# The modulation's product from its eighth chunk on by TensorE, and sigmoid gates written as tanh

### What is the reference?

```python
def hybrid_mixer(u, ...):
    ...
    y_a = y_a.reshape(B, S, A_WIDTH) @ w_branch_a
    ...
    y_b = y_b.reshape(B, S, B_WIDTH) @ w_branch_b
    mg = jax.nn.sigmoid(mgate.astype(jnp.float32)).reshape(B, S, 2, D_MODEL).astype(u.dtype)
    return (mg[:, :, 0] * y_a + mg[:, :, 1] * y_b) @ w_out

def second_block(x, c, w_ada, b_ada, ...):
    c_act = jax.nn.silu(c)
    for l in range(DEPTH):
        mod = c_act @ w_ada[l] + b_ada[l]
        sh1, sc1, gt1, sh2, sc2, gt2 = jnp.split(mod, 6, axis=-1)
        h = _modulate(_rmsnorm(x, g_mix[l]), sh1, sc1)
        x = x + gt1[:, None, :] * _mixer(h, ...)
        h = _modulate(_rmsnorm(x, g_ffn[l]), sh2, sc2)
        a = jnp.square(jax.nn.relu(jnp.einsum('bsd,df->bsf', h, w_ff1[l])))
        x = x + gt2[:, None, :] * jnp.einsum('bsf,fd->bsd', a, w_ff2[l])
    return _rmsnorm(x, g_final)
```

### Which lines change?

From its eighth chunk on (index 7) the modulation's product is made by TensorE: a part is four blocks of 128 rows, and each block's matmul has a column of `c_act`, repeated 32 times, as its stationary operand and writes its own 32 rows of one bank. VectorE gathers each part into `ada_acc` with a factor of 1/32, and the sum over partitions by ones stays. The loads of these chunks move in the order of weights, and those of chunks 10 and 11 come earlier. The gates are written as tanh of half the argument plus one, at their eviction by ScalarE; the missing factor 0.5 goes into the residual sum after `w_out`. VectorE gates the first branch from its bank, where before ScalarE copied it and GpSimd multiplied.

```diff
+        W.split("down0", io["w_down"][0], 0, BANK, before={**with_ada(6, 0, 4), **with_ada(6, 1, 12)})
+        W.split("down1", io["w_down"][0], BANK, BANK, before=with_ada(7, 0, 20))
...
+        in2 = {"q2": (0, BANK, {**with_ada(7, 1, 0), **with_ada(8, 0, 4)}), "gu0": (4 * MW, GU // 2, None),
+               "k2": (MW, BANK, with_ada(8, 1)), "v2": (2 * MW, BANK, with_ada(9, 0, 0)),
+               "gu1": (4 * MW + GU // 2, GU // 2, None), "o2": (3 * MW, BANK, with_ada(9, 1))}
...
+            W.split(f"w_out2_{i}", io["w_out_2"][0], i * BANK, BANK, starts=(4, 0), before=with_ada(10, i, 4 - 4 * i))
...
+            W.split(f"ff1_{i}", io["w_ff1_2"][0], i * BANK, BANK, before={**with_ada(11, 0, 0), **with_ada(11, 1, 4)} if i == 0 else None)
...
+            def ada_part(i, part):
+                slab, = W.chunks[f"ada{i}_{part}"]
+                key = ("ada_part", i, part)
+                bank = fill_next(key, "aux")
+                pe.wait_ge(*landed(slab))
+                for k in range(4):
+                    rows = slice(k * CPAD, (k + 1) * CPAD)
+                    at = 4 * part + k
+                    last = te.matmul(bank.ap[rows, :], c_act[:, at:at + 1].to_broadcast([P, CPAD]), W.view(slab)[:, k, :],
+                                     start=True, stop=True, tile_position=(0, rows.start), skip_group_check=True)
+                last.then_inc(ada_products, 1)
...
             turn_mix2(0, 0)
             turn_mix2(0, 1)
+            ada_part(7, 0)
             chunk = products("q2", uT_h, uT_l, mix2_inputs, pairs[0])
             advance(chunk, 3)
+            ada_part(7, 1)
+            ada_part(8, 0)
             turn_mix2(1, 0)
...
             chunk = products("k2", uT_h, uT_l, mix2_inputs, pairs[0])
             advance(chunk, 5)
+            ada_part(8, 1)
...
+            ada_part(9, 0)
             bank = fill_next("gate_cols", "aux")
...
+            ada_part(9, 1)
             numerators(7)
...
             chunk = products("w_out2_0", uT_h, uT_l, out2_inputs, pairs[0])
             advance(chunk, 1)
+            ada_part(10, 0)
             turn_gated(0)
...
             turn_ffn2(0, 0)
             turn_ffn2(0, 1)
+            ada_part(10, 1)
...
                 if i == 0:
                     advance(chunk, 3)
+                    ada_part(11, 0)
                     turn_ffn2(1, 0)
                     advance(chunk, 1)
                     turn_ffn2(1, 1)
+                    ada_part(11, 1)
...
-                            sc.activation(mg[:, t, half(i)], fills[key].ap[:, :], ACT.Copy,
-                                          scale=rms_x[t]).then_inc(fills[key].emptied, 1)
+                            act.wait_ge(half_scales, t + 1)
+                            sc.activation(mg[:, t, half(i)], fills[key].ap[:, :], ACT.Tanh,
+                                          scale=half_rms_x[t]).then_inc(fills[key].emptied, 1)
...
-            merge_sigmoids(0, 0)
-            merge_sigmoids(0, 1)
...
+            def first_gated(i, t):
+                f = fills[f"branch_a{i}", t]
+                full((f"branch_a{i}", t))
+                taken((f"mg{i}", t))
+                v.scalar_tensor_tensor(xn[:, t, half(i)], mg[:, t, half(i)], 1.0, f.ap[:, :], ALU.add,
+                                       ALU.mult).then_inc(f.emptied, 1)
...
-                v.tensor_tensor(gate, f.ap[:, :], gate, ALU.mult).then_inc(f.emptied, 1)
+                v.scalar_tensor_tensor(gate, gate, 1.0, f.ap[:, :], ALU.add, ALU.mult).then_inc(f.emptied, 1)
...
+            def ada_gather(i, part):
+                f, sums = fills["ada_part", i, part], ada_acc[:, i % 2, :]
...
+                v.scalar_tensor_tensor(sums, f.ap[:, :], 1.0 / CPAD, sums, ALU.mult, ALU.add).then_inc(f.emptied, 1)
...
-            ada_row(8, 0)
-            ada_row(8, 1)
...
+            ada_gather(7, 1)
+            ada_gather(8, 0)
```

More of the change, by code:

```diff
@@ L298, in build @@
         x_sums, rms_x = [columns(2) for _ in range(NT)], [columns(1) for _ in range(NT)]
+        half_rms_x = [columns(1) for _ in range(NT)]
         sub_sums = [columns(4) for _ in range(NT)]
@@ L338, in build @@
             W.split(f"up{i}", io["w_up"][0], c0, n, before=with_ada(i + 1, 1) if n == BANK else None)
-        for i in range(2):
[L340 to L348, removed]
+        W.split("down0", io["w_down"][0], 0, BANK, before={**with_ada(6, 0, 4), **with_ada(6, 1, 12)})
+        W.split("down1", io["w_down"][0], BANK, BANK, before=with_ada(7, 0, 20))
+        GU = NG2 + MW
+        in2 = {"q2": (0, BANK, {**with_ada(7, 1, 0), **with_ada(8, 0, 4)}), "gu0": (4 * MW, GU // 2, None),
+               "k2": (MW, BANK, with_ada(8, 1)), "v2": (2 * MW, BANK, with_ada(9, 0, 0)),
+               "gu1": (4 * MW + GU // 2, GU // 2, None), "o2": (3 * MW, BANK, with_ada(9, 1))}
+        for name, (c0, n, parts) in in2.items():
+            W.split(name, w_in2, c0, n, before=parts)
+        for i in range(2):
+            W.split(f"w_out2_{i}", io["w_out_2"][0], i * BANK, BANK, starts=(4, 0), before=with_ada(10, i, 4 - 4 * i))
         N_FF1 = DFF2 // BANK
         for i in range(N_FF1):
-            W.split(f"ff1_{i}", io["w_ff1_2"][0], i * BANK, BANK, before=with_ada(10 + i // 2, i % 2) if i < 4 else None)
+            W.split(f"ff1_{i}", io["w_ff1_2"][0], i * BANK, BANK, before={**with_ada(11, 0, 0), **with_ada(11, 1, 4)} if i == 0 else None)
         for i in range(2):
@@ L372, in build @@
         steps, values_done = sem("product_steps_done"), sem("values_done")
+        ada_products = sem("ada_products_done")
         unit_high, input_high, scalar_own = sem("unit_high_done"), sem("input_high_done"), sem("scalar_own")
@@ L377, in build @@
         keys_copied = sem("cmp_keys_copied")
-        pc_exp, sub_squared, sigmoids = sem("cmp_probs_exp_done"), sem("subln_squared"), sem("merge_sigmoids_done")
+        pc_exp, sub_squared = sem("cmp_probs_exp_done"), sem("subln_squared")
         gate_logs, head_squares = sem("gate_logs_done"), sem("head_squares_done")
@@ L384, in build @@
         rope_made, small_sums = sem("rope_products_made"), sem("lambda_sums_done")
+        half_scales = sem("half_scales_done")
         stack_made = sem("stacked_identity_made")
@@ L399, in build @@
         cmp_zero, blocks_made, ya_done = sem("cmp_zero"), sem("cmp_blocks_made"), sem("branch_a_input_done")
-        xa_gated, ada_zero, set2 = sem("branch_a_gated"), sem("ada_zero"), sem("mixer2_constants_set")
+        ada_zero, set2 = sem("ada_zero"), sem("mixer2_constants_set")
         gained2, squared2 = sem("heads_gained"), sem("relu_squared")
@@ L404, in build @@
                 [("nsa", h, q) for h in range(NSA_H) for q in range(NT)]
+        ADA_TURNED = 7
         N_ITEMS, N_FILL, TAIL = len(ITEMS), 4 * 8 + 2 * 4, 6
@@ L755, in tensor_program @@
             finish(chunk)
+            n_ada = [0]
+            def ada_part(i, part):
[9 more added lines that the diff above has]
+                last.then_inc(ada_products, 1)
+                n_ada[0] += 1
+                fills[key].full, fills[key].filled = W.slabs[slab]["freed"] = (ada_products, n_ada[0])
             def ada_sum(i):
@@ L759, in ada_sum @@
                 bank = fill_next(key, "aux")
-                pe.wait_ge(ada_rows, KD * (i + 1))
+                if i < ADA_TURNED:
+                    pe.wait_ge(ada_rows, KD * (i + 1))
+                else:
+                    for part in range(2):
+                        taken(("ada_part", i, part))
                 pe.wait_ge(ones_set, 1)
@@ L814, in tensor_program @@
             chunk = products("down1", hid_h, hid_l, hidden_inputs, pairs[1])
-            advance(chunk, 15)
-            ada_sum(7)
             finish(chunk)
@@ L845, in tensor_program @@
             turn_qk("q2", 1)
+            advance(chunk, 2)
+            ada_sum(7)
             finish(chunk)
@@ L1248, in other_products @@
                     for n, _ in enumerate(walk(f"branch_a{i}", highs)):
-                        t = n // 2
                         if i == 0 and n == 1:
@@ L1255, in other_products @@
                             split_high(("yb", n, 0), input_part(uT_h, n, 4))
[L1256 to L1259, removed]
                         yield
@@ L1311, in scalar_program @@
             finish(other)
[L1314 to L1319, removed]
-            merge_sigmoids(0, 0)
-            merge_sigmoids(0, 1)
[L1323 to L1328, removed]
+            finish(walk("branch_b0", highs))
             def split_merged(i, t):
@@ L1439, in scalar_program @@
             chunk = walk("down1", highs)
-            advance(chunk, 15)
-            ada_copy(7, row_e)
-            advance(chunk, 3)
+            advance(chunk, 18)
             square_down(1, 0)
@@ L1478, in scalar_program @@
             empty_qk("q2", 1)
+            advance(chunk, 2)
+            ada_copy(7, row_e)
             finish(chunk)
@@ L1772, in vector_program @@
             own(last)
+            for t in range(NT):
```

(63 more changed lines are left out.)

### What does the profiler show before the change?

One profiled execution on the slowest core, in us unless ns is written; L12 is line 12 of the kernel. 1 busy time (PEld: TensorE's weight loads), 2 busy tenths in 40 slices (PEclk: granted clock), 3 DMA queues, 4 the chain that ended last, 5 costly groups with the idle time before them and its releaser, 6 DMA issues.

```text
span 763.4 us, 9078 instructions
## 1 busy us (share of the span) xinstructions
PE 715.3 (94%) x3487; PEld 582.7 (76%) x3487; DVE 502.7 (66%) x746; ACT 375.1 (49%) x610; POOL 90.1 (12%) x120
## 2 busy tenths in 40 slices
PE   4899999999989999999999978998888999999996
PEld 3787877777867878888988757796667888888885
DVE  5664665656488787777677585765688756445535
ACT  4554555456745445354545435454444645534531
POOL 2442000200131100000000020001103122100000
PEclk9999999999999999999999999999999999999999
DMA  9858632233327687794867758464343884455511
GB/s 325 289 197 292 213 119 67 107 110 111 107 82 275 238 316 276 251 325 155 282 220 263 244 139 295 133 219 155 110 137 136 306 304 162 170 213 168 171 54 56
DMA packets 78715, 148.71 MB, mean 195 GB/s; under 512 B 3284, under 2 KB 13824, under 8 KB 78544
## 3 DMA queue, kind: packets, MB, share of 16 engines
q1 hardware_dynamic: 76464, 142.85, 54.0%
q0 software_dynamic: 1776, 4.58, 2.2%
q10 hardware_dynamic: 432, 0.70, 0.3%
HBM read 147.07 MB, written 1.05 MB: 194 GB/s over the span
## 4 chain that ended last, share of the span: by engine, by line
PE 74%; DVE 13%; ACT 6%; issue 4%; POOL 2%; DMA 1%; SPq 0%; DVEq 0%; ACTq 0%; POOLq 0%
PE bank L472 21%; PE bank L474 21%; PE bank L473 21%; DVE weights_low L1702 5%; PE bank L495 4%; ACT weights_high L1072 3%; PE bank L657 1%; DMA raw_weights<-in_w_in 1%; PE bank L692 1%; PE bank L762 1%; DVE uT_low L1723 1%; POOL stat L2484 1%; PE bank L659 1%; POOL merge_gates L2539 1%; DVE ada_acc L1998 1%
## 5 line engine op out<-in xcount | busy, mean ns | idle before, releaser
L1702 DVE TENSOR_TENSOR weights_low<-raw_weights,weights_high 128x1024 fp32r<-128x1024 f32 (+4 forms) x222 | 258.8, 1181 | 163.3 <-ACT weights_high L1072 160.7
L1072 ACT ACTIVATE weights_high<-raw_weights 128x1024 fp32r<-128x1024 f32 (+4 forms) x222 | 224.3, 1021 | 148.2 <-PE bank L474 140.8
L472 PE MATMUL bank<-weights_high,uT_high 128*128 128x512 f32 (+4 forms) x672 | 269.3, 401 | 12.9 <-DVE uT_low L1723 6.2
L474 PE MATMUL bank<-weights_low,uT_high 128*128 128x512 f32 (+4 forms) x672 | 256.9, 382 | 0.0
L473 PE MATMUL bank<-weights_high,uT_low 128*128 128x512 f32 (+4 forms) x672 | 256.3, 381 | 0.0
L472 PEld LDWEIGHTS bank<-weights_high,uT_high 128*128 128x128 f32 x672 | 128.3, 191 | 40.0 <-issue 10.9
L474 PEld LDWEIGHTS bank<-weights_low,uT_high 128*128 128x128 f32 x672 | 127.8, 190 | 24.2
L473 PEld LDWEIGHTS bank<-weights_high,uT_low 128*128 128x128 f32 x672 | 128.4, 191 | 21.9 <-issue 2.2
L472 PE MATMUL bank<-weights_high,hidden_high 128*128 128x512 f32 x216 | 85.4, 395 | 0.4 <-DVE weights_low L1702 0.4
L474 PE MATMUL bank<-weights_low,hidden_high 128*128 128x512 f32 x216 | 84.2, 390 | 0.0
L473 PE MATMUL bank<-weights_high,hidden_low 128*128 128x512 f32 x216 | 84.1, 389 | 0.0
(11 more groups left out here) (257 smaller groups left out, 586.8 us busy)
## 6 DMA issues: line engine op xcount, KB each, us to landing
raw_weights<-in_w_ff SPq DMA_DIRECT2D x32, 1024.0 KB, 5.4
raw_weights<-in_w_in SPq DMA_DIRECT2D x24, 1024.0 KB, 6.7
raw_weights<-in_w_ada SPq DMA_DIRECT2D x24, 1024.0 KB, 7.4
raw_weights<-in_w_gate SPq DMA_DIRECT2D x10, 1024.0 KB, 5.5
raw_weights<-in_w_up SPq DMA_DIRECT2D x10, 1024.0 KB, 5.4
raw_weights<-in_w_down SPq DMA_DIRECT2D x10, 1024.0 KB, 5.4
raw_weights<-in_w_out SPq DMA_DIRECT2D x8, 1024.0 KB, 5.2
raw_weights<-in_w_in SPq DMA_DIRECT2D x4, 528.0 KB, 6.0
```

The costliest lines, as they stand in the source:

```text
L472: te.matmul(dst, xh, wh, start=u["opens"] and j == 0, stop=False)
L474: last = te.matmul(dst, xh, wl, start=False, stop=u["closes"] and j == u["kn"] - 1)
L1072: sc.activation(high[:, at, 0:u["kn"] * u["n"]].rearrange("p (k n) -> p k n", k=u["kn"]), W.view(u["slab"])[:, u["at"]:u["at"] + u["kn"], ...
L1702: v.tensor_tensor(l, W.view(u["slab"])[:, u["at"]:u["at"] + u["kn"], :], h.bitcast(F32), ALU.subtract).then_inc(unit_low, 1)
```

### How long did it take before?

| | before |
|---|---|
| median of 3 runs | 764.8 us |
| profiled execution | 764.68 us, span 763.4 us, granted clock 0.989 |
| TensorE busy | 715.3 us (94%) |
| VectorE busy | 502.7 us (66%) |
| ScalarE busy | 375.1 us (49%) |
| GpSimd busy | 90.1 us (12%) |
| DMA | 148.71 MB, mean 195 GB/s |

### What was predicted before the run?

TensorE was taken to bound the kernel, with time to win only where it waits: 2 + 6 - 3.5 = 4.5 us won, giving 760.3 us, between 752 and 768.

### What happened to the run time?

Slower: a run takes 4.2% more time than it did.

The kernel takes 797.29 us (median of four runs, 793.38 to 798.68) against 764.35 us before: a ratio of 1.0421, with a 95% interval of 1.0398 to 1.0443. It is 32.9 us slower. The profiled execution has a span of 792.1 us, before 763.4 us.

What follows compares the result with a forecast made beforehand.

Steps and rivals of the forecast that it cites:

- The gates, 2 us won: Join of the two branches: tanh at the gates' eviction and gating on VectorE take sigmoids off the chain; 2 us won.
- VectorE's relief in the second mixer, 6 us won: Second mixer, 440 to 580 us: 40 rows become ten gathers, VectorE sheds some 23 us; with the clock, 6 us won.
- TensorE's ten groups, 3.5 us as delay out of 9.3: Ten added groups of four matmuls, about 0.93 us each, 9.3 us in all, mostly before TensorE's waits; 3.5 us delay.
- The way to the other side: Slots stay taken until TensorE reaches its group; later slabs late at q2, gu0, w_out2, 2 to 3 us each; 770 us.

### Why was the prediction wrong?

Main cause, and the step that failed. The prediction's sum had three terms: 2 us won by the gates, 6 us won by VectorE's relief, 3.5 us lost to TensorE's new matmuls, 4.5 us won in all. It put nothing in for the weight slots, which stood only beside it as a risk. But the kernel became 32.9 us slower, and for 23.2 us of that because each slab of the modulation from the eighth chunk on keeps one of only five weight slots until TensorE comes to it in its program, and the loads behind it wait for that slot. Freeing these slots as soon as the load had landed, with the same loads and as many matmuls (which read a tile of ones in place of the slabs), brought the time from 797.29 to 774.08 us. In the changed kernel the load queue stood up to 26.5 us at a time behind the new matmuls, where the longest wait for VectorE's rows had been 14.9 us; ScalarE then waited 15.1 us for one slab of the second mixer's input weights and 9.1 us for one of the second feed-forward. Moving a single group of four matmuls out of TensorE's wait into the product ahead of it brought 12.6 us alone, with the slots held as before.

The gates, 2 us won: right. With the gates' part alone the kernel took 763.05 us beside 765.25 us. Tanh needed no further table load.

VectorE's relief in the second mixer, 6 us won: this step failed too. The prediction took the rows off a busy VectorE and counted a third of TensorE's waits as theirs, but only two rows of 0.76 and 0.67 us stood on the chain, and it guessed the rest. With the slots given free at landing, the numerators in the other bank and the new matmuls cut to 32 columns, the kernel still took 767.91 us, which is 1.0030 of the kernel before, against 0.9973 with the gates' part alone. So the move of the modulation won nothing net. A little relief can be seen when the kernel with slots freed and bank changed (512 columns) is laid beside the one with the gates alone: from the gate rows of the second mixer to its first pooling window it took 40.3 us against 41.4, one new group included. What it is worth by itself was not separated: the gathers and the waits for them were still there.

TensorE's ten groups, 3.5 us as delay out of 9.3: the price of a group was about right, 1.04 us on the chain at full clock where 0.93 had been estimated. The delay is not settled. Cutting the columns from 512 to 32 brought 2.1 us. But in the kernel with slots freed and bank changed the three stretches that hold eight of the groups (from the last residual sum after `w_down` to the gate rows, from the last pooling window to the first residual sum after `w_out2`, and from there to the last residual sum of all) took 6.1 us more than with the gates alone, and with 32 columns still 4.2 us more; 0.9 us of either is a sum by ones that the change moved into the first of them. So 3.5 us may have been too little.

The way to the other side (slots held too long, so that weights land late): right in mechanism, wrong in size and place. The prediction named the held slots as the strongest risk, but at 2 to 3 us each at `q2`, `gu0` and `w_out2`, 770 us in all. TensorE waited 14.0 us in one piece at `q2`; the second place was `ff1`, with 8.8 us. The trace shows three things that made a late load so dear. The load was asked for 10 us late or more: it went out at 438.21 us, and at 427.59 us with the one group moved. It took 10.49 us, against a median of 5.2 us for loads of these weights in the same trace. And ScalarE's program had the slab's high part ahead of the split of an input that TensorE had finished turning at 437.15 us, so TensorE could not even begin with the slabs it had. The group had been put into a wait of TensorE, which is a late place for it: what was free for TensorE was dear for the slot.

The banks: not seen. Every new group takes one of two auxiliary PSUM banks in turn, which shifts the bank that a pooling window gets, so that it had to wait 3.1 us for VectorE to empty the numerators there. With the numerators in the other bank the kernel took 789.68 us, 7.6 us less; with the slots freed as well the bank gave back 4.1 us. Both gains have an error of some 3 us.

What stays open: with the slots freed and the numerators in the other bank the kernel took 769.99 us, 5.4 us above the kernel before, though the gates win 2.2. Narrow matmuls take 2.1 us off. In that trace one group waits 3.7 us for the gather of another, which VectorE's program has behind a pair of norms; but TensorE's idle time in that stretch is no greater than with the gates alone (4.8 us against 5.8), and its busy time is greater (30.6 us against 26.5). So the added work is the likelier rest; no run took it away whole.

### What carries over to other kernels?

When work moves from one engine to another, follow its input buffer: count from which event the slot comes free, which load stands behind it in the queue, and when that load is needed; a place that costs the new engine nothing can be the one that holds the slot longest. A wait named after a small operation, here the split of an input, should be followed back along the chain until a load or an issue appears. And where banks are handed out in turn, list who gets which bank before and after: one more fill moves all that follow.

### What did the runs show of the hardware?

Four matmuls of 512 columns side by side in four column groups took 1.04 us in the changed kernel (the first line), where one matmul of 512 columns of the same type, with ones, took 0.86 us on the chain of the kernel before (the second line; the count takes in the weight loads): four for 1.2 times the price of one. The Trainium skill, TensorEngine Tiling (Array Packing), section Theoretical Speedup, gives up to four times for a dimension of at most 32; four times 0.86 is 3.44 us, so the trace shows 3.3 times.

```profile
437.15 1.04 PE bank L773 x8
...
428.72 0.86 PE bank L762 x2
```

The eight evictions of the gates took the same time as tanh as they had as copies, in the middle of the attention's exponentials: median 687 ns, before 685 ns.

```profile
L1281 ACT ACTIVATE merge_gates<-bank,stat x8: 682/687/691, 98.7 to 183.5; 128x512 f32<-128x512 f32 x8
```

Table loads fell from nine to eight in the whole kernel, at 1283 ns each. The Trainium skill, ScalarE: Activation LUTs, section Table sets: the hidden batching unit, puts exp and tanh into one set; the trace agrees: between 40 and 221 us, where the eight evictions stand among the exponentials, there is no table load.

A long wait also costs afterwards. TensorE idled 14.0 us ahead of 452.15 us, and the granted clock was 0.66 over the window from 440 to 460 us, a mean of its two levels of 1.2 and 2.4 GHz: 0.50 from 452.1 to 456 us, with TensorE at work, and 1.00 from 458 us. In the chain the matmuls at 465 us, after a second wait, go by at 0.43 us each, and at 467 us again at 0.23:

```profile
464.86 0.43 PE bank L476
465.29 0.43 PE bank L477
465.71 0.43 PE bank L478
466.14 0.43 PE bank L476
466.57 0.38 PE bank L477
466.94 0.23 PE bank L478
```

The late load of `q2` took 10.49 us while GpSimd's queue loaded the pooling matrix, also 1 MB, which took 8.1 us to land; the core's DMA engines were busy 0.90 of that time. The late load of `ff1`, without the pooling matrix beside it, took 5.31 us. Both had one more slab of weights asked for 0.4 us behind them. That the loads of `q2` and of the pooling matrix shared the DMA engines' time is how this reads; no run kept them apart.
